# Feed-forward part boundaries: row-block sums made inside the part and kept in memory, all row low parts on VectorE, and the down product's first tile by feature blocks

## The chip, the cores and the metric

The kernel runs on one core of one Trainium2 chip. The metric is the device time of one execution in microseconds. The time before is a median of 2130.0 us.

## The reference, cut to what matters

One layer of a streaming encoder: `h = x + mixer(x)`, then the feed-forward block that the change is in. 2048 prompt rows and 64 sample rows go through it, 2112 in all.

```python
def block_out(x, pool_o, attn_o, w_out, norm_ffn, w_gate, w_up, w_down):
    h = x + jnp.concatenate([pool_o, attn_o], axis=-1) @ w_out
    hn = rms_norm(h, norm_ffn)
    return h + (jax.nn.silu(hn @ w_gate) * (hn @ w_up)) @ w_down
# D_MODEL = 1024, D_FF = 2816, everything float32
```

## The kernel before

The mixer takes the first 690 us or so; its end writes the normed rows, transposed, to `hn_d` and `h` to `h_d`, both in device memory. The feed-forward block then runs in **3 parts** of 704 rows. A part goes through **11 groups** of 256 features. A group G has two sets of products, set 2G for gate and set 2G + 1 for up, and one down product.

A set is a 2 x 2 block product by Strassen's scheme in Winograd's form: **seven products** m = 0 to 6, each of four 128-row pieces by 352 columns of rows. Its operands are blocks of the weights (four used as they are or summed by `weight_sum`, L1472) and blocks of the rows: `xs[0]`, `xs[3]`, `xs[6]` are three of the four blocks as loaded (b11, b21, b22), and `xs[1]`, `xs[4]`, `xs[2]`, `xs[5]` are sums, made in that order by `rows_sum` (L1499). For precision every operand is split into a high part (made on ScalarE: `rows_high` L1217, `high2` L1200 for weights of gate and up, `high1` L1206 for weights of down) and a low part (raw less high, on VectorE or GpSimd); each product is then three matmuls (L761, L763, L762: high by high, low by high, high by low). The raw data and the low part share their memory (`twin`), so a new raw block can be loaded only when the product that reads the old low part is done.

The seven products of a set share four PSUM banks. VectorE adds them up: `q7_sum` (needs product 1), `u2_sum` (product 2), `result_sum` 1 to 3 (products 4, 5, 6). TensorE's product 4 waits for u2, product 5 for q7, product 6 for the first result sum. `activations(s)` for the up set makes four blocks of activations, `RESULTS` = (feature half, row half) (0,0), (1,1), (1,0), (0,1): a product with silu(gate), its high part on ScalarE, its low part by `low_part` on VectorE (L1550), which counts `al_done`. The down product takes six row tiles j of 128 (the last 64) by two column halves, each over both feature halves c; `accumulate` (L1623) adds each of these 12 units from one of four PSUM banks into `h`, counting `d_free`.

TensorE's order inside a part is products(2G), down(G-1), products(2G+1). **At a part boundary** it is products(2G+1), down(G), then products(2G+2) with new rows. There:

- VectorE goes through `activations` of the last up set (with the sums and lows 0 to 2 of the next set's weights in between), then `accumulate`, which has the four `rows_sum` before its tiles 0 to 3 and row lows 0 and 2 before tiles 4 and 5; row lows 4 and 6 stand in `gate_sums` of the next set.
- GpSimd makes the lows of the last group's down weights in two pieces of 1024 columns (`low1`), then, once the last product is done, row lows 1, 3, 5 and weight lows 3 to 6 of the next set, all at L696.
- ScalarE makes weight highs 0 to 2 of the next set, then `high1`, the highs of the activations, then the seven row highs.
- SP loads b12 and b22 in group 1 into tiles of their own, b11 and b21 when products 0 and 3 of the last set are done, then the next weights, and stores the finished rows (`store_y`).

In `gate_sums` of a part's first set (`now`) the four weight sums of the next set stand after `u2_sum` and `result_sum(s, 1)`; elsewhere they are made in `accumulate` or `activations`. `down` begins with

```python
pe.wait_ge(w1_split, 2 * G + 2)
for j in range(PT_TILES):
    pe.wait_ge(al_done, 4 * G + (3 if PART * (j + 1) <= NB else 4))
```

so its first tile waits for three of the four low parts.

## Time and profile before

| | us |
|---|---|
| median of 3 timed runs | 2130.0 (2129.67 to 2130.1) |
| the profiled execution | 2127.32 |
| its span | 2125.5 |
| TensorE busy | 2083.9 (98%) |
| VectorE busy | 1291.6 (61%) |
| ScalarE busy | 886.5 (42%) |
| GpSimd busy | 787.5 (37%) |
| mean DMA rate over the span | 92 GB/s |

Engines are called PE (TensorE matmul), PEld (its weight loads), DVE (VectorE), ACT (ScalarE), POOL (GpSimd) and SP (the DMA queue's issuer). In a timeline row the columns are start, duration, engine, line of the kernel, operation, output and inputs with their shapes, count, and in brackets the idle time just before with what ended it. The duration of a matmul includes its passage through the array; the next one starts earlier than that. Where TensorE's idle time is given to "issue", the profile shows no releaser. A row that merges operations (x2) starts with the first of them.

### The profile page before, as it was taken

How to read it: one execution, taken by the hardware profiler on the slowest of the kernel's cores; microseconds unless marked ns; L12 is line 12 of the kernel's file. 1: busy time of each engine (PE TensorE's matmuls, PEld its weight loads, DVE VectorE, ACT ScalarE, POOL GpSimd, SP SyncE). 2: the span in 40 equal slices, each digit the busy share in tenths (PEclk: the TensorE clock that was granted, in tenths of full speed). 3: DMA queues.
4: the chain of work that ended last, by engine and by line, in shares of the span. 5: the costliest groups of instructions: out<-in, count | busy, mean ns of one | idle time of the engine just before them, and what ended most of it. 6: DMA issues, size and time to landing. Idle time of an engine off the chain costs nothing.

```text
span 2125.5 us, 33480 instructions
## 1 busy us (share of the span) xinstructions
PE 2083.9 (98%) x12486; PEld 1887.2 (89%) x12486; DVE 1291.6 (61%) x2068; ACT 886.5 (42%) x2149; POOL 787.5 (37%) x497
## 2 busy tenths in 40 slices
PE   7999999999999999999999999999998999999998
PEld 7888888887887899999997899999997899999997
DVE  5655555553123566666667766666768766666765
ACT  6666666653344533333334333333334333333331
POOL 0000000043333643544354643544355543544352
PEclk9999999999999999999999999999999999999999
DMA  6111111034664522222223432222223422222221
GB/s 187 32 38 41 41 40 37 26 110 141 212 220 142 174 89 78 80 80 68 73 79 118 158 101 71 75 80 80 71 70 126 149 68 73 79 80 75 71 74 74
DMA packets 236729, 195.59 MB, mean 92 GB/s; under 512 B 20749, under 2 KB 216122, under 8 KB 236570
## 3 DMA queue, kind: packets, MB, share of 16 engines
q1 hardware_dynamic: 236570, 193.46, 29.5%
q8 instruction: 101, 1.65, 0.3%
q14 instruction: 58, 0.48, 0.1%
HBM read 158.50 MB, written 35.03 MB: 91 GB/s over the span
## 4 chain that ended last, share of the span: by engine, by line
PE 91%; DVE 3%; issue 2%; ACT 2%; DMA 1%; SPq 1%; POOL 1%; DVEq 0%; ACTq 0%
PE ps L761 26%; PE ps L763 26%; PE ps L762 26%; PE ps L862 3%; PE ps L836 2%; PE ps L848 1%; PE ps L957 1%; PE ps L780 1%; DVE xs_lo L1504 1%; PE ps L959 1%; PE ps L824 1%; PE ps L955 1%; DVE xs_lo_raw L1499 1%; SPq L454 1%; PE ps L888 1%
## 5 line engine op out<-in xcount | busy, mean ns | idle before, releaser
L696 POOL TENSOR_TENSOR w_lo<-w_lo_raw,w_hi 128x512 fp32r<-128x512 f32 (+1 forms) x232 | 388.7, 1681 | 592.9 <-PE ps L763 413.7
L761 PE MATMUL ps<-xs_hi,w_hi 128*128 128x352 f32 x1848 | 597.1, 323 | 10.4 <-issue 3.9
L763 PE MATMUL ps<-xs_lo,w_hi 128*128 128x352 f32 x1848 | 597.3, 323 | 0.0
L761 PEld LDWEIGHTS ps<-xs_hi,w_hi 128*128 128x128 f32 x1848 | 347.5, 188 | 14.4 <-issue 13.0
L1623 DVE TENSOR_TENSOR h<-ps,h 128x512 f32<-128x512 f32 (+1 forms) x396 | 272.0, 688 | 134.2 <-PE ps L763 127.3
L763 PEld LDWEIGHTS ps<-xs_lo,w_hi 128*128 128x128 f32 x1848 | 350.6, 190 | 0.0
L762 PE MATMUL ps<-xs_hi,ws_lo 128*128 128x352 f32 x1056 | 339.3, 321 | 0.0
L696 POOL TENSOR_TENSOR ws_lo<-ws_lo_raw,w_hi 128x512 fp32r<-128x512 f32 x200 | 287.4, 1438 | 120.0 <-DVE ws_lo_raw L1472 76.3
L1200 ACT ACTIVATE w_hi<-ws_lo_raw 128x512 fp32r<-128x512 f32 x264 | 165.5, 627 | 336.3 <-DVE ws_lo_raw L1472 331.0
L761 PE MATMUL ps<-w_hi,act_hi 128*128 128x512 f32 x660 | 259.0, 392 | 10.1 <-issue 9.8
L762 PE MATMUL ps<-w_hi,act_lo 128*128 128x512 f32 x660 | 258.4, 391 | 0.0
L763 PE MATMUL ps<-w_lo,act_hi 128*128 128x512 f32 x660 | 258.2, 391 | 0.0
L762 PE MATMUL ps<-xs_hi,w_lo 128*128 128x352 f32 x792 | 255.4, 322 | 0.0
L761 PE MATMUL ps<-wg_hi,xt_hi 128*128 128x384 f32 (+3 forms) x612 | 219.3, 358 | 0.0
L763 PE MATMUL ps<-wg_lo,xt_hi 128*128 128x384 f32 (+3 forms) x612 | 216.2, 353 | 0.0
L762 PE MATMUL ps<-wg_hi,xt_lo 128*128 128x384 f32 (+3 forms) x612 | 215.9, 353 | 0.0
L762 PEld LDWEIGHTS ps<-xs_hi,ws_lo 128*128 128x128 f32 x1056 | 198.5, 188 | 0.0
L725 POOL CAST wu_hi<-wu_lo_raw 128x1024 fp32r<-128x1024 f32 x2 | 2.1, 1037 | 442.2 <-DMA wu_lo_raw<-in_w_out 442.2
L761 PEld LDWEIGHTS ps<-w_hi,act_hi 128*128 128x128 f32 x660 | 125.0, 189 | 36.2 <-issue 11.3
L762 PEld LDWEIGHTS ps<-xs_hi,w_lo 128*128 128x128 f32 x792 | 149.2, 188 | 1.2
L763 PEld LDWEIGHTS ps<-w_lo,act_hi 128*128 128x128 f32 x660 | 124.8, 189 | 26.3
L762 PEld LDWEIGHTS ps<-w_hi,act_lo 128*128 128x128 f32 x660 | 124.9, 189 | 24.7
(125 smaller groups left out, 3282.4 us busy)
## 6 DMA issues: line engine op xcount, KB each, us to landing
w_lo_raw<-in_w_gate SPq DMA_DIRECT2D x66, 512.0 KB, 5.1
w_lo_raw<-in_w_up SPq DMA_DIRECT2D x66, 512.0 KB, 5.1
w_lo_raw<-in_w_down SPq DMA_DIRECT2D x66, 512.0 KB, 4.1
xload<-in_x_prompt SPq DMA_DIRECT2D x16, 512.0 KB, 4.1
mix_d<-o_st SPq DMA_DIRECT2D x64, 128.0 KB, 1.8
xt_lo_raw<-mix_d SPq DMA_DIRECT2D x16, 512.0 KB, 6.5
wg_hi_raw<-in_x_prompt SPq DMA_DIRECT2D x16, 512.0 KB, 5.7
h_d<-wg_hi_raw SPq DMA_DIRECT2D x16, 512.0 KB, 2.8
```

Of the source, the lines that this page charges most:

```text
L454: sp.dma_start(dst, src, allow_slow_non_contiguous=True).then_inc(semaphore, 16)
L696: nc.gpsimd.tensor_tensor(lo, raw, hi.bitcast(F32), ALU.subtract).then_inc(done, 1)
L761: nc.tensor.matmul(out, s_hi, m_hi, start=first, stop=False, skip_group_check=partial)
L762: nc.tensor.matmul(out, s_lo, m_hi, start=False, stop=False, skip_group_check=partial)
L763: return nc.tensor.matmul(out, s_hi, m_lo, start=False, stop=final, skip_group_check=partial)
L780: last = nc.tensor.transpose(bank[:, rows * i:rows * (i + 1)], xn[0:rows, PART * k:PART * (k + 1)], ident[0:rows, 0:rows])
L824: last = nc.tensor.transpose(bank[:, rows * i:rows * (i + 1)], qn[0:rows, n % 2, PART * i:PART * (i + 1)], ident[0:rows, 0:rows])
L836: last = nc.tensor.matmul(ps[:, 4 + e, KEYS * c + k0:KEYS * (c + 1)], qt_sb[half, n % 2, c].rearrange("p j t -> p (j t)"), kt_sb[half, g, ...
L848: last = nc.tensor.transpose(ps[0:keys, 6 + col // 512, col % 512:col % 512 + PART], s_sb[:, n % 3, e, S_KEY + PART * w:S_KEY + PART * w + ...
L862: last = nc.tensor.matmul(out[:, :, CHUNK * c:CHUNK * (c + 1)], v_sb[k0:k1, value_slot(t) - 1 + own, HD * g:HD * (g + 1)], pt_sb[k0:k1, n ...
L1200: nc.scalar.activation(w2_hi[:, m], raw_of(s, m), ACT.Copy).then_inc(w2_high, 1)
L1623: nc.vector.tensor_tensor(out, ps[0:rows, di % 4, :], out, ALU.add).then_inc(d_free, 1)
```

## The change

Inside the part, the sums of the next part's row blocks are made two blocks at a time in two tiles, `turn_a` and `turn_b`: VectorE makes one at the end of `gate_sums` in each of groups 2, 4, 5 and 6, in place, and SP stores each to a new array `sums_d` in device memory. During the last set SP loads blocks 2 to 6 (three sums, b21, b22) into `xs_raw` as the products free them; blocks 0 and 1 stay in the turning tiles. All seven row lows of a later part are made on VectorE, 0 to 4 before tiles 1 to 5 of `accumulate`, 5 and 6 in `gate_sums`; row highs go in the order 0 to 6. GpSimd keeps weight lows 3 to 6 there, now after the last `al_done`. In the last group of each part `low1` is cut into four pieces of 512 columns, and weight high 2 of the next set goes behind `high1` on ScalarE. `down` takes its first tile by feature halves: both column halves with c = 0 after the first low part, then both with c = 1 after the third. In `gate_sums` of a part's first set the weight sums move: for part 0 the first of them goes ahead of `u2_sum`, for later parts behind row low 6, and the third behind `result_sum(s, 1)`.

The diff, cut to its core (renamed semaphores and the unchanged first part of the row sums are left out):

```diff
...
+            def next_rows(p, j):
+                a, b, done = turn_a[:, :, :], turn_b[:, :, :], 4 * (p - 1)
+                def store_sum(n, src):
+                    sp.wait_ge(x_sum, 4 * p + n + 1)
+                    sp.dma_start(sums_d[:, p - 1, n], src).then_inc(sums_stored, 16)
+                if j == 1:
+                    rows_stored(p)
+                    if p > 1:
+                        sp.wait_ge(xs_split_dve, 4 + PRODUCTS * (p - 2) + 2)
+                    load(a, rows_block(p, 0, 1), turn_a_loaded)
+                    load(b, rows_block(p, 1, 1), turn_b_loaded)
+                elif j == 2:
+                    store_sum(0, b)
+                elif j == 3:
+                    sp.wait_ge(sums_stored, 16 * (done + 1))
+                    load(b, rows_block(p, 0, 0), turn_b_loaded)
+                elif j == 4:
+                    store_sum(1, a)
+                    load(b, rows_block(p, 1, 1), turn_b_loaded)
+                elif j == 5:
+                    sp.wait_ge(sums_stored, 16 * (done + 2))
+                    store_sum(2, b)
+                    load(a, rows_block(p, 1, 0), turn_a_loaded)
+                elif j == 6:
+                    sp.wait_ge(sums_stored, 16 * (done + 3))
+                    store_sum(3, a)
+                    load(b, rows_block(p, 0, 0), turn_b_loaded)
+                elif j == 7:
+                    sp.wait_ge(sums_stored, 16 * (done + 4))
+                    load(a, sums_d[:, p - 1, 0], turn_a_loaded)
+            def load_blocks(p):
+                for m, src in ((2, sums_d[:, p - 1, 2]), (3, rows_block(p, 1, 0)), (4, sums_d[:, p - 1, 1]),
+                               (5, sums_d[:, p - 1, 3]), (6, rows_block(p, 1, 1))):
+                    sp.wait_ge(product_done, after_product(last_set(p), m))
+                    load(xs_raw[:, m], src, block_loaded[m])
...
+            def low1(G, cuts=1):
                 for c in range(2):
+                    for n in range(cuts):
+                        cols = slice(1024 // cuts * n, 1024 // cuts * (n + 1))
+                        low(w1_high, 2 * G + c + 1, w1_lo[:, c, cols], w1_raw[:, c, cols], w1_hi[:, c, cols], w1_split)
...
                 if j == GROUPS - 1:
-                    low1(G)
+                    low1(G, 2)
                     if p + 1 < PARTS:
-                        pool.wait_ge(product_done, after_product(2 * G + 1, PRODUCTS - 1))
-                        for rows, m in ((1, 1), (0, 3), (0, 4), (1, 3), (0, 5), (1, 5), (0, 6)):
-                            if rows:
-                                rows_low(p + 1, m)
-                            else:
-                                low2(2 * G + 2, m)
+                        pool.wait_ge(al_done, 4 * G + 4)
+                        for m in range(3, PRODUCTS):
+                            low2(2 * G + 2, m)
...
             def down(G):
-                pe.wait_ge(w1_split, 2 * G + 2)
-                for j in range(PT_TILES):
+                pe.wait_ge(w1_split, 2 * G + 2 + 2 * ((G + 1) // GROUPS))
+                for c in range(2):
+                    pe.wait_ge(al_done, 4 * G + (1, 3)[c])
+                    for nh in range(2):
+                        di = d_index(G, 0, nh)
+                        if c == 0 and di >= 4:
+                            pe.wait_ge(d_free, di - 3)
+                        cols = slice(512 * nh, 512 * (nh + 1))
+                        last = split_products(ps[:, di % 4, :], act_hi[:, c, 0:PART], act_lo[:, c, 0:PART],
+                                              w1_hi[:, c, cols], w1_lo[:, c, cols], c == 0, c == 1)
+                        if c == 1:
+                            last.then_inc(d_ready, 1)
+                for j in range(1, PT_TILES):
...
                 if G + 1 < NG:
-                    for m in range(3):
-                        high2(s + 1, m)
+                    high2(s + 1, 0)
+                    high2(s + 1, 1)
+                    if j < GROUPS - 1:
+                        high2(s + 1, 2)
                 high1(G)
+                if j == GROUPS - 1 and G + 1 < NG:
+                    high2(s + 1, 2)
...
+            def next_rows_sum(p, n):
+                a, b = turn_a[:, :, :], turn_b[:, :, :]
+                dve.wait_ge(turn_a_loaded, 16 * (3 * (p - 1) + (1, 1, 1, 2)[n]))
+                dve.wait_ge(turn_b_loaded, 16 * (4 * (p - 1) + (1, 2, 3, 3)[n]))
                 need(dve, x_sum, 4 * p + n)
+                out, other = (b, a) if n % 2 == 0 else (a, b)
+                nc.vector.tensor_tensor(out, out, other, ALU.subtract).then_inc(x_sum, 1)
...
                 q7_sum(s)
                 if now and p > 0:
-                    rows_low(p, 4)
+                    rows_low(p, 5)
+                elif now:
+                    weight_sum(s + 1, 0)
                 u2_sum(s)
+                if now and p > 0:
+                    rows_low(p, 6)
+                    weight_sum(s + 1, 0)
                 if now:
-                    if p > 0:
-                        rows_low(p, 6)
-                    for n in range(3):
-                        weight_sum(s + 1, n)
+                    weight_sum(s + 1, 1)
                 result_sum(s, 1)
                 if now:
+                    weight_sum(s + 1, 2)
                     weight_sum(s + 1, 3)
                 result_sum(s, 2)
                 result_sum(s, 3)
+                if p + 1 < PARTS and j in (2, 4, 5, 6):
+                    next_rows_sum(p + 1, (2, 4, 5, 6).index(j))
...
-                    if j < 4:
-                        if group < GROUPS - 1:
-                            weight_sum(2 * G + 3, j)
-                        elif p + 1 < PARTS:
-                            rows_sum(p + 1, j)
-                    elif group == GROUPS - 1 and p + 1 < PARTS:
-                        rows_low(p + 1, X_LOWS_DVE[j - 4])
+                    if j < 4 and group < GROUPS - 1:
+                        weight_sum(2 * G + 3, j)
+                    elif j > 0 and group == GROUPS - 1 and p + 1 < PARTS:
+                        rows_low(p + 1, j - 1)
```

## Rows read from the trace of the kernel before

**Rows 1.** Windows: length, busy PE, PEld, DVE, ACT, POOL, clock, DMA share, GB/s

```profile
1140.00:1190.00 50.00, 42.13 (x216) 37.47 (x216) 44.64 (x50) 22.41 (x31) 34.87 (x14) 0.93 0.44 146
...
1190.00:1620.00 430.00, 430.00 (x2405) 401.05 (x2404) 286.03 (x459) 147.53 (x266) 199.80 (x134) 1.00 0.28 85
```

**Rows 2.** Timeline of TensorE, one steady group: down, next products, next down

```profile
1076.28 0.40 PE L761 MATMUL ps<-w_hi,act_hi 128*128 128x512 f32 x1
...
1091.73 0.32 PE L761 MATMUL ps<-xs_hi,w_hi 128*128 128x352 f32 x1
...
1118.61 0.40 PE L761 MATMUL ps<-w_hi,act_hi 128*128 128x512 f32 x1
```

**Rows 3.** Timeline of TensorE, first part boundary

```profile
1147.34 0.32 PE L763 MATMUL ps<-xs_lo,w_hi 128*128 128x352 f32 x1
...
1152.00 0.77 PE L761 MATMUL ps<-w_hi,act_hi 128*128 128x512 f32 x1 [4.34 <-issue]
...
1171.89 0.40 PE L761 MATMUL ps<-xs_hi,w_hi 128*128 128x352 f32 x1 [1.77 <-issue]
...
1185.59 0.40 PE L761 MATMUL ps<-xs_hi,w_hi 128*128 128x352 f32 x1 [1.57 <-DVE sg L1527]
```

**Rows 4.** Timeline of TensorE, second part boundary and the last down product

```profile
1623.95 0.32 PE L763 MATMUL ps<-xs_lo,w_hi 128*128 128x352 f32 x1
...
1628.61 0.77 PE L761 MATMUL ps<-w_hi,act_hi 128*128 128x512 f32 x1 [4.33 <-issue]
...
1648.49 0.45 PE L761 MATMUL ps<-xs_hi,w_hi 128*128 128x352 f32 x1 [2.14 <-issue]
...
2102.94 0.32 PE L763 MATMUL ps<-xs_lo,w_hi 128*128 128x352 f32 x1
...
2104.36 0.47 PE L761 MATMUL ps<-w_hi,act_hi 128*128 128x512 f32 x1 [1.10 <-issue]
```

**Rows 5.** Timeline of VectorE, first part boundary

```profile
1144.30 1.86 DVE L1550 TENSOR_TENSOR act_lo<-aa,act_hi 128x352 fp32r<-128x352 f32 x1
...
1146.08 2.70 DVE L1540 TENSOR_TENSOR aa<-aa,sg 128x352 f32<-128x352 f32 x1
...
1151.38 0.53 DVE L1550 TENSOR_TENSOR act_lo<-aa,act_hi 128x352 fp32r<-128x352 f32 x1
...
1153.48 1.62 DVE L1499 TENSOR_TENSOR xs_lo_raw<-b 128x1408 f32<-128x1408 f32 x1
...
1166.83 1.28 DVE L1623 TENSOR_TENSOR h<-ps,h 128x512 f32<-128x512 f32 x2
...
1168.03 3.76 DVE L1504 TENSOR_TENSOR xs_lo<-xs_lo_raw,xs_hi 128x1408 fp32r<-128x1408 f32 x1
```

**Rows 6.** Timeline of GpSimd, weight lows inside the part and at the boundary

```profile
1120.53 1.29 POOL L696 TENSOR_TENSOR w_lo<-w_lo_raw,w_hi 128x512 fp32r<-128x512 f32 x1 [4.36 <-ACT w_hi L1200]
...
1142.89 5.50 POOL L696 TENSOR_TENSOR w_lo<-w_lo_raw,w_hi 128x1024 fp32r<-128x1024 f32 x2 [9.50 <-ACT w_hi L1206]
```

**Rows 7.** Timeline of ScalarE, first part boundary, the down weights' highs

```profile
1141.77 1.99 ACT L1206 ACTIVATE w_hi<-w_lo_raw 128x1024 fp32r<-128x1024 f32 x2
```

**Rows 8.** Windows again, the stretches at half clock after the two boundaries

```profile
1152.00:1157.20 5.20, 5.20 (x12) 4.10 (x13) 3.13 (x5) 3.66 (x4) 0.47 (x1) 0.50 0.00 0
...
1628.60:1631.50 2.90, 2.89 (x7) 2.35 (x8) 2.34 (x4) 2.28 (x3) 0.00 (x0) 0.50 0.01 3
```

**Rows 9.** Timelines of TensorE and VectorE, part 0's first two sets

```profile
701.82 0.32 PE L761 MATMUL ps<-xs_hi,w_hi 128*128 128x352 f32 x1
...
703.85 0.69 DVE L1472 TENSOR_TENSOR ws_lo_raw<-w_lo_raw 128x512 f32<-128x512 f32 x1 [3.10 <-DMA w_lo_raw<-in_w_up]
...
718.51 0.40 PE L761 MATMUL ps<-xs_hi,w_hi 128*128 128x352 f32 x1 [1.18 <-DVE u L1514]
```

**Rows 10.** DMA issues near the first boundary: KB each, median us to landing

```profile
xs_lo_raw<-hn_d SPq DMA_DIRECT2D x2, 704.0 KB, 4.9
...
w_lo_raw<-in_w_down SPq DMA_DIRECT2D x2, 512.0 KB, 3.7
```

More of the change, by code:

```diff
@@ L91 @@
 X_LOWS_POOL = (1, 3, 5)
+X_SUMS = (1, 4, 2, 5)
 def rows_of(t):
@@ L200, in build @@
         h_d = nc.dram_tensor("h_d", (TOKENS, D_MODEL), F32, kind="Internal").ap()
+        sums_d = nc.dram_tensor("sums_d", (PART, PARTS - 1, 4, HALF_K, NB), F32, kind="Internal").ap()
         ps = ctx.enter_context(nc.psum_tensor("ps", [PART, 8, 512], F32))
@@ L302, in build @@
         xs_loaded = sem("xs_loaded")
-        b12_loaded = sem("b12_loaded")
-        b22_loaded = sem("b22_loaded")
-        b11_loaded = sem("b11_loaded")
-        b21_loaded = sem("b21_loaded")
+        turn_a_loaded = sem("turn_a_loaded")
+        turn_b_loaded = sem("turn_b_loaded")
+        block_loaded = [sem(f"block_loaded{m}") for m in range(PRODUCTS)]
         w2_loaded = [sem(f"w2_loaded{i}") for i in range(2)]
@@ L442, in rows_raw @@
         def rows_raw(p, m):
-            return b22[:, :, :] if m == 6 and p > 0 else xs_raw[:, m]
+            if p > 0 and m < 2:
+                return (turn_b, turn_a)[m][:, :, :]
+            return xs_raw[:, m]
         def d_index(G, j, nh=0):
@@ L678, in _ @@
                     load_down(G)
-                if j == 1 and p + 1 < PARTS:
-                    load_second_halves(p + 1)
-                if j == GROUPS - 1 and p + 1 < PARTS:
-                    load_first_halves(p + 1)
+                if p + 1 < PARTS:
+                    next_rows(p + 1, j)
+                    if j == GROUPS - 1:
+                        load_blocks(p + 1)
                 if j == 0:
@@ L1210, in rows_high @@
                     act.wait_ge(product_done, after_product(last_set(p), m))
-                if m in (1, 4, 2, 5):
-                    act.wait_ge(x_sum, 4 * p + (1, 4, 2, 5).index(m) + 1)
-                elif p == 0:
+                    if m == 0:
+                        act.wait_ge(turn_b_loaded, 16 * 4 * p)
+                    elif m == 1:
+                        act.wait_ge(turn_a_loaded, 16 * 3 * p)
+                    else:
+                        act.wait_ge(block_loaded[m], 16 * p)
+                elif m in X_SUMS:
+                    act.wait_ge(x_sum, X_SUMS.index(m) + 1)
+                else:
                     act.wait_ge(xs_loaded, 16 * 4)
-                else:
-                    act.wait_ge({0: b11_loaded, 3: b21_loaded, 6: b22_loaded}[m], 16 * p)
                 nc.scalar.activation(xs_hi[:, m], rows_raw(p, m), ACT.Copy).then_inc(xs_high, 1)
@@ L1345, in _ @@
                 if j == GROUPS - 1 and p + 1 < PARTS:
-                    for m in X_HIGHS:
+                    for m in range(PRODUCTS):
                         rows_high(p + 1, m)
@@ L1479, in weight_low, with first_rows_sum @@
                     .then_inc(w2_split_dve, 1)
[L1481 to L1499 removed]
+            def first_rows_sum(n):
+                m = X_SUMS[n]
+                dve.wait_ge(xs_loaded, 16 * 4)
+                need(dve, x_sum, n)
+                a, b = ((6, 4), (4, 0), (6, 4), (3, 2))[n]
+                nc.vector.tensor_tensor(xs_raw[:, m], xs_raw[:, a], xs_raw[:, b], ALU.subtract).then_inc(x_sum, 1)
@@ L1501, in rows_low @@
             def rows_low(p, m):
-                dve.wait_ge(x_sum, 4 * p + (2 if m == 0 else 4))
-                dve.wait_ge(xs_high, PRODUCTS * p + X_HIGHS.index(m) + 1)
+                dve.wait_ge(xs_high, PRODUCTS * p + m + 1)
                 nc.vector.tensor_tensor(xs_lo[:, m], rows_raw(p, m), xs_hi[:, m].bitcast(F32), ALU.subtract)\
@@ L1664, in _ @@
                 if 9 <= i < 13:
-                    rows_sum(0, i - 9)
+                    first_rows_sum(i - 9)
                 elif i >= 13:
-                    rows_low(0, X_LOWS_DVE[i - 13])
+                    first_rows_low(X_LOWS_DVE[i - 13])
                 out_add(i, 0)
```

59 lines of the change are left out of this document (18 added, 41 removed).

## The prediction

> **What bounds the kernel now.** I read the windows by stretch first. Inside a part TensorE is busy 430.00 of 430.00 us; in the 50 us around a part boundary it is busy 42.13, while VectorE is busy 44.64 [rows 1]. So nothing inside a part can be gained, only lost, and the boundaries are short of VectorE and of what VectorE waits for. Next I read TensorE's timeline. One group takes 42.33 us (1118.61 - 1076.28), of which the down product takes 15.45 (1091.73 - 1076.28); the other 26.88 are 14 products of 1.92 [rows 2]. Eleven groups are 465.6 us. From the last matmul of part 0's products to that of part 1's it is 1623.95 - 1147.34 = 476.6, and to that of part 2's 2102.94 - 1623.95 = 479.0 [rows 3, 4]. So the **first boundary costs 11.0 us, the second 13.4**, and the last down product starts 1.3 us late (2104.36 against 2102.94 + 0.16). Together **25.7 us** are within reach of this change.
>
> Where they lie: after the last product of a part TensorE stands from 1147.5 to 1152.0; then it runs at half clock to 1157.2 (granted 0.50, 12 matmuls in 5.20 us, so 0.22 each at full clock and 2.6 us lost) [rows 3, 8]. It stands again before the next part's first product (1.77) and before that set's last product (1.57). The second boundary has the same 4.33, 2.9 us at half clock, and 2.14 before the first product [rows 4, 8].
>
> What ends the first stand: the down product waits for the third low part of the activations, done by VectorE at 1151.9. Two operations ahead of it on VectorE, with both sources in SBUF, took 1.86 and 2.70 us where 0.53 is the usual price [rows 5]; both ended just after one of the two 1024-wide operations that GpSimd ran from 1142.89 to 1148.39 [rows 6]. The sums and row lows show the same: a 1408-wide operation takes 1.62 alone and 3.76 beside GpSimd. Operations with a PSUM source don't stretch: two accumulates take 1.28 in the same stretch [rows 5].
>
> **The change part by part.** Times are those of the first boundary; the second has the same gap and gets the same.
>
> (1) Down's first tile by feature blocks. Its first six matmuls (1.3 us) wait for the first low part and the weights' lows only. On ScalarE the weights' highs go one operation ahead: they start as soon as the second weight high is done, about one product (1.9) earlier than now, at 1139.9 in place of 1141.77 [rows 7]. Their DMA is asked for when the down product before ends (1091.73 + 42.33 = 1134.1) and lands 3.7 us later [rows 10], so it does not hold them. GpSimd's four half pieces of 1.29 [rows 6] then start at 1141.1 and take turns with VectorE, one operation each: second weight low 1142.4 to 1142.9, sum 1144.2 to 1144.8, third low 1146.1 to 1146.7, first low part 1147.9 to 1148.4. VectorE loses about 3.8 us to them, against 1.3 + 2.2 = 3.5 now, so the third low part stays at 1151.9. TensorE starts the first piece at 1148.5, works to 1149.8, waits to 1152.0. **Left of the 4.5 us are 1.0 + 2.2 = 3.2 per boundary, 6.4 in all.** At the end of the kernel no pieces overlap the chain (VectorE there has little else), the first piece starts at once and covers the 1.3.
>
> A rule bears on this. GpSimd's two long operations made VectorE lose 1.34 and 2.17 us [rows 5, 6]. The Trainium skill ("SBUF — State Buffer", section "Who interferes with whom") says that a VectorE operation with two SBUF inputs and a GpSimd operation exclude each other, the second to issue blocking fully until the first is done. By it cutting an operation in two does not shorten what GpSimd holds; it offers VectorE four places to be held up instead of two. The trace agrees with the blocking; what it makes of the time is rival B.
>
> (2) Sums out of the boundary. Four sums (1.62 alone) leave the accumulates, and stand inside the part behind the gate results of groups 2, 4, 5 and 6. Price there: 1.6 of VectorE plus up to 1.29 for a GpSimd low that gets in behind it, then the weight sum 0.7: the first accumulate ends some 4.1 us after the down product's start. Four PSUM banks of 1.3 us each must be full before TensorE waits for it, 5.3 us: **hidden, 1.2 us to spare.** If the cover were gone: 8 sums x 1.6 = 13 us; a gain is excluded, since TensorE is busy 430 of 430 there. The DMAs behind them (per boundary four stores, seven loads of 704 KB, one to three in a group) stand on SP after the down weights; a load takes about 4.9 us [rows 10], and each is asked for some 20 us before its sum. SP's waits (a sum made, a store landed) are for things a group old; the next weight loads queue behind them without loss. Each could make a weight load land up to one load (4.9) later; the next weights are asked for at least half a group before use (21 us), and the down weights stand ahead on SP, so between 0 and nothing that TensorE sees: I take 0.
>
> (3) Row lows on VectorE, row blocks loaded late. Seven lows of 1.6 are 11 us, five between the accumulates; GpSimd keeps four weight lows of 1.29 there. VectorE is free at 1153.5, where its first sum starts now [rows 5]. Fourteen accumulates at 0.64 and five lows make 17, with 0.2 lost to turns, so it ends at about 1170.5. TensorE ends down at 1152.0 + 15.45 - 1.3 = 1166.1 and needs only the low that was made at 1156.4: **the 1.77 stand goes.** Its fifth product starts at 1173.8 and needs the u2 sum; VectorE does q7, the sixth low, then u2 (0.5 + 1.6 + 0.5, less the overlap of neighbours) by 1172.8: **1.0 us to spare**. The result sum for the seventh is at 1176.3, needed at 1177.7: the 1.57 goes too, and with it the second boundary's losses of this kind. Late is next the u2 sum. The row blocks: five DMAs, issued 1.92 apart from 1139.9; even one at a time at 4.9 us [rows 10] the last lands at 1164.4, and its low is wanted at 1172.8, after a high on ScalarE. Behind them on SP is the next set's weight load (two of 512 KB), then by 1171.5 at worst, wanted by 1168.6 on ScalarE and 1174.3 on VectorE: 0 to 3 us. I take 0, because the two row loads now overlap with other loads and still land in 4.9 [rows 10].
>
> (4) Clock. Falls came with stands of 4.34, 4.33 and 2.14 us, none with 1.77, 1.57 or 1.10 [rows 3, 4, 8]. What is left is 1.0 and 2.2 with 1.3 of work between: either. Bounds 0 and 5.2 for both boundaries (half of 5.2 us, twice); I take **one fall, 1.5**.
>
> (5) The first set of part 0 (a cost). VectorE's first weight sum for the next set now stands ahead of the u2 sum, and it waits for its weights' DMA: it starts at 703.85 after 3.10 us of waiting [rows 9]. u2 then comes at 705.0, and the fifth product, which starts at 701.82 now, waits for it: TensorE stands 3.3 us. The result sum comes before the last two weight sums, so a stand before the seventh product (1.2) goes; set 0 ends 2.0 later. Part of this is given back at 718.51, where TensorE now waits 1.18 for a chain behind a store of the last rows; that chain moves by about 1.25, since ScalarE's copy of these rows comes behind the high of the second weight sum, which a turn of GpSimd moves to 706.5. So **1.25 without a fall of the clock, 2.5 with one**; 3.3 lies between the 2.14 and 4.34 that came with falls: I take 2.5.
>
> **Sum.** 25.7 - 6.4 - 1.5 - 2.5 = 15.3 us less. Against the profiled execution (span 2125.5, time 2127.3) that is 2112.0; the median of the timed runs is 2.7 higher, 2130.0, and the forecast goes by it: **2114.7**.
>
> **Rivals.**
> A. VectorE falls behind in the next part's first set. If each of GpSimd's four weight lows stands before a row low, that is 5.2 us in place of the 0.2 of my schedule; u2 comes at 1177.8, 4.0 after it is needed, twice: 2114.7 + 8 = 2122.7. It decides from 1.0 us on. For it: the row low at 1168.03 took 3.76. Against: these four start together, before VectorE's first row low, and accumulates don't hold them up.
> B. The cut pieces hold up the activations: four times 1.29 = 5.2 before the third low part instead of 3.5, so 1.6 more per boundary, and the clock falls at both, 1.5 more: 2119.4. For it: GpSimd now starts while VectorE still has three operations with SBUF sources ahead of the chain. Against: the weight lows absorb those turns before product five is done.
> C. No change: the first piece moves early but VectorE's whole load decides, A at its worst with later waits of the same kind, some 6 us a boundary, with (5): 2127 to 2130.
> D. Slower: the in-part sums. If a turning block lands later than about 1.2 us past the end of the gate products, TensorE waits one for one, eight times. From 2.5 us each it is slower (20 us against 15.3 + 4.3); at 3 us 2138. Against: some 20 us between issue and need.
>
> **How the numbers follow.** Forecast 0.58 (2110 to 2119), A 0.20, B 0.10, C 0.07, D 0.05. Faster by over 0.2% (4.3 us, about what a measurement of this kernel tells from no change) are the first three: 0.87, same 0.08, slower 0.05. The low end has no fall of the clock and stands of 2 us: 2110. The high end takes in A: 2123. Outside are C, D and a little below.
>
> **What would show it.** Right: TensorE's timeline with two stands near 1.0 and 2.2 at a boundary, none before the next part's first product; 430 of 430 inside a part; a stand near 3.3 before the fifth product of part 0's first set, released by u2. Wrong: a stand before the fifth product of the next part (A), the third low part later than 4.4 after the last product (B), VectorE waiting for a turning block (D).

## The result and the profile after

| | before | after |
|---|---|---|
| median, us | 2129.84 (2127.88 to 2130.1, 4 runs) | 2108.99 (2108.55 to 2110.5, 4 runs) |
| profiled execution, us | 2127.32 | 2108.96 |
| its span, us | 2125.5 | 2107.1 |
| TensorE busy, us | 2083.9 | 2078.7 |
| VectorE busy, us | 1291.6 | 1286.7 |
| GpSimd busy, us | 787.5 | 764.3 |

After stands to before as 0.9906, 95% interval 0.9893 to 0.9918: **20.9 us faster, where 15.3 were forecast.** The time lies 1 us under the low end of the range.

Windows of the kernel after, with the columns of [rows 1]:

```profile
706.90:710.30 3.40, 3.40 (x15) 2.90 (x15) 1.81 (x3) 3.01 (x9) 2.20 (x2) 0.58 0.01 2
717.00:1140.00 423.00, 423.00 (x2360) 394.09 (x2359) 285.81 (x454) 145.19 (x261) 196.52 (x130) 1.00 0.33 101
1140.00:1190.00 50.00, 47.90 (x270) 44.37 (x269) 44.55 (x59) 24.78 (x36) 26.02 (x15) 1.00 0.72 242
1190.00:1610.00 420.00, 420.00 (x2342) 391.09 (x2341) 283.06 (x451) 143.31 (x259) 196.49 (x130) 1.00 0.32 96
1610.00:1660.00 50.00, 47.88 (x269) 44.35 (x269) 44.80 (x60) 26.14 (x38) 26.03 (x15) 1.00 0.75 251
```

TensorE works 47.90 of the 50 us around the first boundary, where it was 42.13 [rows 1], and its granted clock is 1.00 there, not 0.93. VectorE's load in that stretch is the same (44.55 against 44.64), although four sums have left it: three row lows came in from GpSimd, and the stretch holds more of the next set. The inside of the parts is still full (423.00 of 423.00, 420.00 of 420.00) with the eight sums in it. The only half clock left in the feed-forward block is the first row, in part 0's first set.

TensorE's timeline of after, its stands and the last matmul of each part's products, beside [rows 3, 4, 9]:

```profile
705.01 0.40 PE L794 MATMUL ps<-xs_hi,w_hi 128*128 128x352 f32 x1 [2.88 <-DVE u L1571]
...
1148.94 0.40 PE L794 MATMUL ps<-xs_hi,w_hi 128*128 128x352 f32 x1 [1.09 <-DVE aa L1584]
...
1150.77 0.32 PE L796 MATMUL ps<-xs_lo,w_hi 128*128 128x352 f32 x1
1150.93 0.39 PE L794 MATMUL ps<-w_hi,act_hi 128*128 128x512 f32 x1
...
1153.49 0.50 PE L794 MATMUL ps<-w_hi,act_hi 128*128 128x512 f32 x1 [1.01 <-DVE act_lo L1607]
...
1617.16 0.40 PE L794 MATMUL ps<-xs_hi,w_hi 128*128 128x352 f32 x1 [1.09 <-DVE aa L1584]
...
1619.00 0.32 PE L796 MATMUL ps<-xs_lo,w_hi 128*128 128x352 f32 x1
...
1621.72 0.50 PE L794 MATMUL ps<-w_hi,act_hi 128*128 128x512 f32 x1 [1.02 <-DVE act_lo L1607]
...
2085.93 0.32 PE L796 MATMUL ps<-xs_lo,w_hi 128*128 128x352 f32 x1
2086.09 0.40 PE L794 MATMUL ps<-w_hi,act_hi 128*128 128x512 f32 x1
```

The stand of 4.34 before the down product is gone, and so are all those before the next part's products (1.77, 1.57 and 2.14). What is left per boundary is 1.09 **before the last product of the part** (L1584 is the first result sum) and 1.01 before the second half of down's first tile. From the end of part 0's products to that of part 1's it is 1619.00 - 1150.77 = 468.23, then 2085.93 - 1619.00 = 466.93. Against the 465.6 of eleven full groups that is 2.6 and 1.3 lost; the first boundary's stand before the last product lies ahead of the first mark and costs another 1.3 (the difference between the two). Together **5.2 us are still lost at the boundaries.** The last down product follows its products without a gap (2086.09 after 2085.93).

VectorE and GpSimd at the first boundary of after, beside [rows 5, 6]:

```profile
1143.28 1.67 DVE L1533 TENSOR_TENSOR ws_lo<-ws_lo_raw,w_hi 128x512 fp32r<-128x512 f32 x1
1144.88 1.77 DVE L1527 TENSOR_TENSOR ws_lo_raw<-w_lo_raw,ws_lo_raw 128x512 f32<-128x512 f32 x1
...
1147.01 1.35 DVE L1533 TENSOR_TENSOR ws_lo<-ws_lo_raw,w_hi 128x512 fp32r<-128x512 f32 x1
1148.28 0.51 DVE L1584 TENSOR_TENSOR aa<-ps,q 128x352 f32<-128x352 f32 x1
1148.71 1.16 DVE L1607 TENSOR_TENSOR act_lo<-aa,act_hi 128x352 fp32r<-128x352 f32 x1
...
1152.91 0.53 DVE L1607 TENSOR_TENSOR act_lo<-aa,act_hi 128x352 fp32r<-128x352 f32 x1
...
1167.27 1.61 DVE L1561 TENSOR_TENSOR xs_lo<-xs_lo_raw,xs_hi 128x1408 fp32r<-128x1408 f32 x1
...
1173.70 0.52 DVE L1571 TENSOR_TENSOR u<-ps,p 128x352 f32<-128x352 f32 x1
```

```profile
1143.08 6.41 POOL L729 TENSOR_TENSOR w_lo<-w_lo_raw,w_hi 128x512 fp32r<-128x512 f32 x4 [7.58 <-ACT w_hi L1253]
...
1161.81 2.76 POOL L729 TENSOR_TENSOR ws_lo<-ws_lo_raw,w_hi 128x512 fp32r<-128x512 f32 x1
```

The four pieces take turns with four VectorE operations of weights and activations, which take 1.67, 1.77, 1.35 and 1.16 where 0.5 to 0.7 is usual; the chain to the third low part (1152.91) runs undisturbed after that. Among the accumulates it is GpSimd that is held up (2.76 for a 512-wide low that takes 1.29 alone, [rows 6]); VectorE's first row low takes 1.73, the other six keep their 1.6.

### The profile page after: what moved, and what is told of

It reads as the page before. It is cut to its first block, busy times and chain, and to the rows that moved or that the text cites. A ratio compares the mean times of both kernels' runs of the same rounds, so it can differ in the third digit from the quotient of the medians.

```text
span 2107.1 us, 33497 instructions
## 1 busy us (share of the span) xinstructions
PE 2078.7 (99%) x12486; PEld 1885.2 (89%) x12486; DVE 1286.7 (61%) x2074; ACT 886.4 (42%) x2149; POOL 764.3 (36%) x497
## 4 chain that ended last, share of the span: by engine, by line
PE 94%; ACT 2%; DVE 2%; issue 1%; DMA 1%; SPq 1%; DVEq 0%; ACTq 0%
PE ps L794 27%; PE ps L796 27%; PE ps L795 27%; PE ps L895 3%; PE ps L869 2%; PE ps L881 1%; PE ps L1004 1%; PE ps L813 1%; PE ps L1006 1%; PE ps L1002 1%; PE ps L857 1%; ACT s_sb L1180 1%; SPq L460 1%; PE ps L912 1%; PE ps L921 0%
```

## Experiments

Two questions were open: what each part of the change is worth, and where the 5.6 us beyond the forecast come from. Where profiles are compared, spans are counted from the four transposes that end the mixer (699.56 in after, 699.1 to 701.6 in the others), since that start differs between executions of any of these kernels.

### The two main parts, each without the other

**e10: the sums alone.** The kernel after with all but the sums undone (row lows 1, 3 and 5 on GpSimd again; the down product, its weights' pieces and highs, and the place of part 0's first weight sum as before). Three small things stay as in after: row low 4 comes among the accumulates, the third weight sum of a first set stands behind its first result sum, and GpSimd waits for the last low part. The core of the edit:

```diff
...
-                for c in range(2):
-                    pe.wait_ge(al_done, 4 * G + (1, 3)[c])
...
+                for j in range(PT_TILES):
...
-                    elif j > 0 and group == GROUPS - 1 and p + 1 < PARTS:
-                        rows_low(p + 1, j - 1)
+                    elif j in (1, 2, 4) and group == GROUPS - 1 and p + 1 < PARTS:
+                        rows_low(p + 1, {1: 0, 2: 2, 4: 4}[j])
```

> The changed kernel with everything undone but the sums: they are made inside the part and stored; the down product's first tile, the pieces and the order of the down weights, row lows 1, 3 and 5 on GpSimd and the first set stand as in the kernel before. Theory 1, two bounds one behind the other (TensorE's stand until the third low part, then VectorE's sums): the sums alone take away only what lies behind the down product, 1.8 + 1.6 and 2.1 + 1.0 us of stands; the first stands of about 4.4 us and the falls of the clock after them stay, and the last down starts 1.1 late: 12 to 15 of the 25.7 us stay, so 11 to 14 less than before, 2117 to 2120. The down part alone gained 4, both together 23 with the first set as before; so the two would add up to 15 to 18, and 5 to 8 come only from having both. Theory 2, the parts add up: 23 - 4 = 19 less than before, 2111.5.

Measured: 2118.63 us (2116.81 to 2119.32) against 2129.23, 0.9949 [0.9932, 0.9965]: 10.6 less. TensorE's stands from the first boundary on, all of them:

```profile
1152.60 0.77 PE L798 MATMUL ps<-w_hi,act_hi 128*128 128x512 f32 x1 [4.35 <-issue]
...
1625.31 0.51 PE L798 MATMUL ps<-w_hi,act_hi 128*128 128x512 f32 x1 [4.35 <-issue]
...
2093.88 0.47 PE L798 MATMUL ps<-w_hi,act_hi 128*128 128x512 f32 x1 [1.09 <-issue]
```

Everything behind the down product is gone, the front is untouched. Theory 1 holds; theory 2's 2111.5 would be 0.9917, outside the interval.

**e9: the down product alone.** The kernel before with the first tile by feature halves, the four pieces and the earlier highs:

```diff
...
-                for j in range(PT_TILES):
+                for c in range(2):
+                    pe.wait_ge(al_done, 4 * G + (1, 3)[c])
...
-                    low1(G)
+                    low1(G, 2)
...
-                    for m in range(3):
-                        high2(s + 1, m)
+                    high2(s + 1, 0)
+                    high2(s + 1, 1)
...
+                if j == GROUPS - 1 and G + 1 < NG:
+                    high2(s + 1, 2)
```

> The kernel before with the down product's part of the change alone: first tile by feature halves, four pieces of the down weights' lows, their highs one operation earlier. Sums and row lows as before. My theory: the stand of 4.5 us at each boundary becomes 2.5, the clock does not fall there (2.6 and 1.4), the last 1.3 goes: 9 less at the front; the stands before the next part's first, fifth and seventh product grow, since VectorE is not done earlier: some 4 given back, 2125. Rival (the down product's part makes most of the gain, the rest was covered): 2114.

Measured: 2126.75 us (2123.33 to 2128.46, 11 runs) against 2130.57, 0.9982 [0.9974, 0.9991]: 3.8 less, nearer to the theory (2125) than to the rival (2114). TensorE at its first boundary, without the smaller stands that follow:

```profile
1147.75 0.40 PE L763 MATMUL ps<-xs_hi,w_hi 128*128 128x352 f32 x1 [1.10 <-DVE aa L1544]
1152.30 0.50 PE L763 MATMUL ps<-w_hi,act_hi 128*128 128x512 f32 x1 [1.02 <-DVE act_lo L1567]
1163.49 0.47 PE L763 MATMUL ps<-w_hi,act_hi 128*128 128x512 f32 x1 [1.38 <-DVE h L1640]
1167.36 0.47 PE L968 MATMUL ps<-w_hi,act_hi 128*128 128x512 f32 x1 [0.91 <-DVE h L1640]
1171.51 0.63 PE L763 MATMUL ps<-xs_hi,w_hi 128*128 128x352 f32 x1 [2.06 <-issue]
```

The front is that of after to 0.01 us, and then it is given back: with the sums still between the accumulates TensorE now waits for VectorE inside the down product (1.38, 0.91), again before the next part (2.06, with 0.52 as the granted clock from 1171.5 to 1174.9), and before the fifth and the seventh product of its first set (1.25 and 0.94). So the two parts remove two bounds that stand one behind the other. Alone they give 3.8 and 10.6; together, with part 0's first weight sum where it was before (e1 below), 23.0.

**e2: everything but the down product's new tile.**

```diff
-                for c in range(2):
-                    pe.wait_ge(al_done, 4 * G + (1, 3)[c])
...
-                for j in range(1, PT_TILES):
+                for j in range(PT_TILES):
```

> The changed kernel with the down product's first tile as before, both feature halves of a column half together. My theory: 1.36 us of matmuls no longer stand ahead of the third low part: 1.3 more at each boundary and 1.3 at the end, 2112.9; each fall of the clock that the longer stand of 2.5 us brings adds up to 1.7, so up to 2116.3. Rival (VectorE's load after the down product decides, and an earlier start of it is given back): 1.3 from the end alone, 2110.3.

Measured: 2115.74 us (2114.76 to 2117.89) against 2130.53, 0.9934 [0.9921, 0.9946], in the span forecast for it. TensorE before down at the second boundary (the first has 2.44):

```profile
1624.10 0.77 PE L794 MATMUL ps<-w_hi,act_hi 128*128 128x512 f32 x1 [2.43 <-issue]
```

Each is 1.4 longer than the 1.0 of after; the clock fell at the second (granted 0.55 from 1624.1 to 1627.5), and the last down starts 1.1 late again. Two times 1.4, one fall of 1.5 and 1.1 are 5.4; the medians differ by 6.7, the profiles from the mixer's end by 4.9. In part 0's first set this execution stands 3.23 and keeps its clock (granted 1.00), where after lost it behind 2.88.

### The details of the down weights

**e3: two pieces of 1024 columns,** otherwise as after.

```diff
-                    low1(G, 2)
+                    low1(G)
...
```

> The changed kernel with GpSimd's lows of the down weights in two pieces of 1024 columns again, not four of 512, but still started early. My theory: each piece of about 2.4 us holds up one weight operation of VectorE, the first result sum comes about 2.3 us later and the stand before the seventh product grows by that; the third low part comes 1.2 later: 2.4 more in all, 2111.4. Rival B of the prediction (four pieces hold VectorE up in four places, so cutting costs): 1.6 a boundary less, 2105.8.

Measured: 2112.61 us (2110.58 to 2113.34), 0.9917 [0.9903, 0.993]. VectorE, and TensorE before the last product:

```profile
1144.17 2.78 DVE L1533 TENSOR_TENSOR ws_lo<-ws_lo_raw,w_hi 128x512 fp32r<-128x512 f32 x1
1146.88 2.87 DVE L1527 TENSOR_TENSOR ws_lo_raw<-w_lo_raw,ws_lo_raw 128x512 f32<-128x512 f32 x1
...
1151.36 0.40 PE L794 MATMUL ps<-xs_hi,w_hi 128*128 128x352 f32 x1 [2.63 <-DVE aa L1584]
```

Rival B is turned round; its 2105.8 would be 0.9884, outside the interval. Two long turns hold VectorE 4.3 us (2.78 and 2.87 where 0.69 is usual), four short ones 3.4, and both long turns lie ahead of the first result sum; of four short ones the last falls behind it. So cutting the pieces saves 1.5 us per boundary at the last product and costs 1.0 and 0.7 at the second half of down's first tile, where only 0.36 is left here, at the second boundary: 1.4 in all. With the longer stand the clock falls at the first boundary (granted 0.55 from 1152.2 to 1155.7, 1.6 us). The medians differ by 3.6, the profiles from the mixer's end by 1.7: this execution, too, keeps its clock in part 0's first set, behind a stand of 2.91. The trace agrees with the blocking that the Trainium skill states ("SBUF — State Buffer", section "Who interferes with whom"); what it adds is that the place of a turn among VectorE's operations decides what it costs TensorE.

**e5: the weights' highs in their old place** on ScalarE, behind the third high of the next set.

```diff
-                    high2(s + 1, 0)
-                    high2(s + 1, 1)
-                    if j < GROUPS - 1:
-                        high2(s + 1, 2)
+                    for m in range(3):
+                        high2(s + 1, m)
                 high1(G)
-                if j == GROUPS - 1 and G + 1 < NG:
-                    high2(s + 1, 2)
```

> The changed kernel with ScalarE's order of before at the end of a part: third weight high ahead of the down weights' highs, so that GpSimd's four pieces start 1.9 us later. My theory: the stand before the seventh product (1.1) goes, but the pieces now hold up the activations; the third low part comes 0.6 later, the weights' lows are done at 1.3 us after the products, so the stands sum to 3.2 in place of 2.5 a boundary: 2110.5, and up to 1.7 more for each fall of the clock. Rival (the early start only costs the seventh product its stand): 2.2 less, 2106.8.

Measured: 2111.15 us (2109.02 to 2112.38), 0.9909 [0.9896, 0.9923]; as the first theory had it; the rival's 2106.8 would be 0.9889, just outside. TensorE at its first boundary:

```profile
1153.41 0.50 PE L794 MATMUL ps<-w_hi,act_hi 128*128 128x512 f32 x1 [1.79 <-POOL w_lo L729]
1155.46 0.50 PE L794 MATMUL ps<-w_hi,act_hi 128*128 128x512 f32 x1 [0.40 <-DVE act_lo L1603]
```

The stand before the last product is gone, but down's first piece waits for GpSimd's lows: 1.79 + 0.40 in place of 1.09 + 1.01, as good as the same, with one fall of the clock more (at the second boundary). From the mixer's end it takes 1.9 more than after, 1.7 of it that fall. So the earlier highs are worth a fall of the clock in some executions, and else nothing that can be told: of the four timed runs two took 2109.0 and 2110.3 at a mean granted clock of 0.998, two 2112.0 and 2112.4 at 0.996.

### Row lows on VectorE, and the slack of the sums

**e6: row lows 1, 3 and 5 of a later part on GpSimd again,** otherwise as after.

```diff
-                        for m in range(3, PRODUCTS):
-                            low2(2 * G + 2, m)
+                        for rows, m in ((1, 1), (0, 3), (0, 4), (1, 3), (0, 5), (1, 5), (0, 6)):
+                            if rows:
+                                low(xs_high, PRODUCTS * (p + 1) + m + 1, xs_lo[:, m], rows_raw(p + 1, m), xs_hi[:, m], xs_split_pool)
+                            else:
+                                low2(2 * G + 2, m)
...
```

> The changed kernel with three of a later part's seven row lows on GpSimd again (blocks 1, 3, 5, mixed with the weight lows as before). My theory: GpSimd's pieces of 3.2 us hold up VectorE's row lows, a low of block 0 or 2 takes 3 to 4.7 us as before, and stands of some 2 us come back before the next part's first set's products: 4 to 7 more, 2113 to 2116. Rival A (seven row lows are VectorE's limit, so giving three away helps or does nothing): 2109 or less.

Measured: 2110.41 us (2108.72 to 2111.52), 0.9906 [0.9893, 0.992], the ratio of after. Its only stands at the first boundary:

```profile
1149.31 0.40 PE L798 MATMUL ps<-xs_hi,w_hi 128*128 128x352 f32 x1 [1.08 <-DVE aa L1586]
1153.86 0.50 PE L798 MATMUL ps<-w_hi,act_hi 128*128 128x512 f32 x1 [1.02 <-DVE act_lo L1609]
```

My theory for this part, 4 to 7 us, falls. The collisions come as expected (a row low of VectorE takes 3.48 at 1159.33, one of GpSimd 4.63 at 1165.19), but no stand comes back before the next part's products. With the sums gone, it makes no difference that these runs can tell which engine makes the row lows; from the mixer's end the profiles differ by 0.7.

**e7: each sum inside the part made twice as long,** by a second operation of the same width (the maximum of the tile with itself).

```diff
...
-                nc.vector.tensor_tensor(out, out, other, ALU.subtract).then_inc(x_sum, 1)
+                nc.vector.tensor_tensor(out, out, other, ALU.subtract).then_inc(x_sum_once, 1)
+                dve.wait_ge(x_sum_once, 4 * (p - 1) + n + 1)
+                nc.vector.tensor_tensor(out, out, out, ALU.max).then_inc(x_sum, 1)
```

> The changed kernel with every sum inside the part followed by one more VectorE operation of the same width (the maximum of the tile with itself, 1.6 us), eight in all. Theory 1, the sums are hidden behind the four PSUM banks of the next down product, with up to 2 us to spare in the profile of the changed kernel: the second operation costs 0 to 0.9 us at each place, 0 to 7 us in all, I say 3: 2112. Rival 1, there is no slack (what the sums take is already all that fits): 1.6 each, 13 us: 2122. Rival 2, there is much more slack than four banks: no change, 2109.

Measured: 2110.33 us (2108.88 to 2110.69) against 2129.23, 0.9908 [0.9893, 0.9922]; from the mixer's end 0.3 more than after. VectorE in group 2:

```profile
782.39 1.61 DVE L1552 TENSOR_TENSOR turn_b<-turn_b,turn_a 128x1408 f32<-128x1408 f32 x1
784.04 1.62 DVE L1554 TENSOR_TENSOR turn_b<-turn_b 128x1408 f32<-128x1408 f32 x1
...
786.18 1.28 DVE L1685 TENSOR_TENSOR h<-ps,h 128x512 f32<-128x512 f32 x2
```

The first accumulate ends at 786.8; down's fifth unit needs its bank at 787.2. Even doubled the sums are hidden, with 0.4 us left, and all eight take 1.61 to 1.62 us: no GpSimd low gets in ahead of them. I had expected 3 us lost (2112); the time is that of the rival with more slack.

### The clock

**e4: the kernel before with TensorE kept busy.** In front of the down product at a part boundary, 17 matmuls of the 128 x 128 identity with itself into a bank that down then overwrites (34 in the trace, two for each). They and the wait for that bank are all that is added.

```diff
                 if G % GROUPS == 0:
+                    pe.wait_ge(d_free, d_index(G - 1, 0) - 3)
+                    for _ in range(17):
+                        nc.tensor.matmul(ps[:, 0, 0:PART], ident[:, :], ident[:, :], start=True, stop=True)
                     down(G - 1)
```

> The kernel before with 17 idle matmuls of 128 x 128 (some 3.7 us) between the last products of parts 0 and 1 and the down product, into a bank that the down product overwrites; they take part in no result. It measures what the half clock costs by itself. My theory: the clock no longer falls at the two down products (2.6 and 1.4 us of half clock in the profile of before), part of it is given back at the stand before the next part's first product, which VectorE sets: 2 to 4 us less than before, 2126 to 2128. Rival (VectorE decides the whole boundary): no change.

Measured: 2124.5 us (2122.83 to 2125.75) against 2130.57, 0.9971 [0.9961, 0.9982]: 6.1 less, more than forecast. Windows behind the two down starts, beside [rows 8]:

```profile
1154.20:1159.40 5.20, 5.20 (x23) 4.30 (x24) 4.64 (x7) 3.67 (x4) 0.46 (x1) 1.00 0.01 4
1630.10:1633.10 3.00, 2.98 (x13) 2.49 (x14) 2.44 (x4) 2.29 (x3) 0.00 (x0) 1.00 0.01 3
```

In the same 5.2 us there are 23 matmuls where there were 12 [rows 8]. But the clock is not all that differs. VectorE and GpSimd meet in another order too; the row lows that set out together at the first boundary:

```profile
1168.46 1.61 DVE L1507 TENSOR_TENSOR xs_lo<-xs_lo_raw,xs_hi 128x1408 fp32r<-128x1408 f32 x1
...
1168.46 4.70 POOL L696 TENSOR_TENSOR xs_lo<-xs_lo_raw,xs_hi 128x1408 fp32r<-128x1408 f32 x1
```

VectorE's three row lows ahead of u2 take 1.61 + 3.45 + 2.59 = 7.7 us, where it is 7.0 at the first boundary of before's first profile and 10.1 in its second (e11 below). Counted as in the prediction, each boundary now costs 10.3, against 11.0 at that first boundary and 13.4 at the others. So 6.1 is what the filling was worth with what it did to that order; how much of it is the clock alone is not shown. After leaves no stand over 1.1 at the boundaries and has no half clock there.

### The first set, and a better version

**e1: the first weight sum of part 0 behind u2 again,** as before, the rest as after.

```diff
-                elif now:
-                    weight_sum(s + 1, 0)
                 u2_sum(s)
+                if now and p == 0:
+                    weight_sum(s + 1, 0)
```

> The changed kernel with one thing undone: in part 0's first set the first weight sum of the next set stands behind the u2 sum again. My theory: the 2.88 us stand before the fifth product and the half clock that follows it go, the old stands of about 1.2 come back in part, and everything after starts 2.1 us earlier: 2106.9 against 2109.0. Rival (the chain behind the store of the last rows decides the start of part 0 anyway): no difference, 2109.0.

Measured: 2107.53 us (2106.71 to 2108.5) against 2130.53, 0.9894 [0.988, 0.9907]. The stand before the fifth product is gone and with it the half clock; 2.12 stand in the second set instead, behind the chain that the prediction named at 718.51:

```profile
719.47 0.40 PE L794 MATMUL ps<-xs_hi,w_hi 128*128 128x352 f32 x1 [2.12 <-DVE u L1571]
```

From the mixer's end it takes 2.0 less than after: that is the price of this edit.

**e8: e1 with two further moves.** In part 0's second set u2 goes ahead of the weight sum and low 0; at a boundary the third weight low goes behind the last low part of the activations.

```diff
-                if more:
+                if more and s > 1:
                     weight_sum(s + 1, 0)
                     weight_low(s + 1, 0)
                 u2_sum(s)
+                if s == 1:
+                    weight_sum(s + 1, 0)
+                    weight_low(s + 1, 0)
...
                 act_product(G, 0)
-                if more:
+                late = more and (s + 1) % (2 * GROUPS) == 0
+                if more and not late:
                     weight_low(s + 1, 2)
...
                 low_part(G, 3)
+                if late:
+                    weight_low(s + 1, 2)
```

> The changed kernel with three moves: the first weight sum of part 0's first set behind u2 again; in part 0's second set u2 ahead of the first weight sum, which waits for a DMA; at a boundary the third weight low behind the last low part of the activations. My theory: the stands of 2.9 in the first set and of 2.1 in the second go, and the stand before the seventh product (1.1 at each boundary) goes with most of the third low part's lateness, while u2 of the next part's first set still comes in time: 2.1 + 2 + 2.4 less, 2102.5. Rival (the weight low is late then and VectorE falls behind in the next set): only the 4 us of part 0, with as much lost at the boundaries as won, 2105 or more.

Measured: 2107.24 us (2106.0 to 2107.94), 0.9891 [0.9876, 0.9906]: no gain over e1 that can be told, and 4.7 above what I had expected. TensorE at its first boundary:

```profile
1152.16 0.49 PE L794 MATMUL ps<-w_hi,act_hi 128*128 128x512 f32 x1 [1.70 <-DVE act_lo L1607]
```

The stand before the last product is gone, but the one before the second half of down's first tile grew from 1.01 to 1.70: the chain to the third low part, not the order ahead of it, is the bound. Nor did the move in part 0 help: the 2.12 of e1 became 1.60 and 1.05 before two later products. By the medians e1 and e8 are the fastest versions, some 1.5 us under after.

### What the first profile of before had hidden

**e11: the kernel before, unchanged, profiled once more.**

> The kernel before, unchanged, for a second profile. Theory 1, what set its first profiled execution (2127.3) below its median (2130) is the clock: where it falls at the boundaries and in the mixer differs from execution to execution; the second profile shows longer stretches at half clock, with the stands of TensorE at the boundaries the same within 0.3 us, and a mixer that ends 0 to 2 us later. Rival, the stands differ: another length of wait before the down product or before the next part's first set.

Measured: 2130.65 us, span 2128.9, 3.4 more than the first profile. TensorE:

```profile
1148.21 0.32 PE L763 MATMUL ps<-xs_lo,w_hi 128*128 128x352 f32 x1
1152.87 0.77 PE L761 MATMUL ps<-w_hi,act_hi 128*128 128x512 f32 x1 [4.33 <-issue]
1172.75 0.40 PE L761 MATMUL ps<-xs_hi,w_hi 128*128 128x352 f32 x1 [2.01 <-issue]
1178.58 0.40 PE L761 MATMUL ps<-xs_hi,w_hi 128*128 128x352 f32 x1 [1.74 <-issue]
1183.90 0.40 PE L761 MATMUL ps<-xs_hi,w_hi 128*128 128x352 f32 x1 [1.23 <-DVE u L1514]
...
1627.26 0.32 PE L763 MATMUL ps<-xs_lo,w_hi 128*128 128x352 f32 x1
```

Part 0's end to part 1's is 479.05 here, 13.4 over eleven groups; in the first profile it was 476.6, 11.0 over. The mixer's end is 0.7 later; that and the 2.4 are nearly all of the 3.4. The stands differ: behind the start of the down product they sum to 5.9 here (2.01, 1.74, 1.23, 0.94) and to 3.5 in the first profile (1.77, 0.19, 1.57), which is the 2.4. So my theory (the clock alone) falls, and the rival holds. Where it parts, in the first profile, VectorE and GpSimd:

```profile
1172.91 1.61 DVE L1504 TENSOR_TENSOR xs_lo<-xs_lo_raw,xs_hi 128x1408 fp32r<-128x1408 f32 x1
...
1172.90 4.72 POOL L696 TENSOR_TENSOR xs_lo<-xs_lo_raw,xs_hi 128x1408 fp32r<-128x1408 f32 x1
```

and in the second:

```profile
1173.77 4.70 DVE L1504 TENSOR_TENSOR xs_lo<-xs_lo_raw,xs_hi 128x1408 fp32r<-128x1408 f32 x1
...
1173.76 3.23 POOL L696 TENSOR_TENSOR xs_lo<-xs_lo_raw,xs_hi 128x1408 fp32r<-128x1408 f32 x1
```

Two row lows of 1408 columns set out within 0.01 us of each other. Once VectorE's went through and GpSimd's took 4.72; once it was the other way round and VectorE took 4.70, 3.1 more. The first profile of before was the lucky one at this boundary; its second boundary (13.4 lost) and both of the second profile were not (at the second boundary VectorE's took 4.64 and 4.65; in the second profile the last products end at 2106.25, 478.99 after part 1's: 13.4 again).

## Why the prediction was right and where it failed

The direction, the two bounds and their order were right; the size was 5.6 us short (20.9 against 15.3), and the range missed by 1. Step by step:

**The baseline, and the offset to the median: this step failed, and it is the largest.** The prediction put 25.7 us within reach by one profiled execution and carried the 2.7 between that execution and the median over to after, as if it lay outside the change. By the second profile 13.4 + 13.4 + 1.3 = 28.1 are in reach; the 2.4 more came from a tie between two row lows at the boundary, which the change takes apart. In after the profiled execution (2108.96) and the median (2108.99) are the same. The low end of the range, 2110, already had no fall of the clock and shorter stands than the 5.2 that are left, so what lies below it is due to this step. The two profiles show the two outcomes; that the timed runs of before (2126.72 to 2133.71 over the batches) spread for this reason is only argued.

**(1) The stands left: mis-sized and misplaced.** 6.4 were forecast, 5.2 are left. The sequence of turns was drawn up rightly: the same four operations of VectorE lose to them. What was overlooked is that the first result sum stands behind three of the turns and that the last product waits for that sum, although the kernel's description says so. So TensorE stands 1.1 before the last product, not 1.0 and 2.2 after it, and down's first piece starts at once. The turns cost VectorE 1.0 + 1.1 + 0.7 + 0.6 = 3.4 (by the rows of VectorE above), not 3.8, so the third low part came a little earlier too. The last down's 1.3 went, as forecast.

**(4) The clock: 1.5 forecast, nothing measured** at the boundaries. The bounds were 0 and 5.2, and the value between them was taken because 2.2 seemed to be left in one piece; the longest stand there is 1.1. In e2, e3 and e5, with stands of 2.4, 2.6 and 1.8, one boundary of two loses its clock.

**(5) The first set: 2.5 forecast, 2.0 measured** (after against e1), with the stand (2.88 against 3.3), its fall of the clock and the part given back in the second set all there. That the clock falls was not certain: e2 and e3 stand 3.23 and 2.91 at the same place and keep it.

**(2) The sums: right.** Hidden, no loss in 843 us inside the parts. The 1.2 to spare was too small by the 1.29 of a GpSimd low that never comes in (e7): some 2 us.

**(3) Row lows on VectorE: right in its forecast, wrong in its weight.** No stand before the next part's products, u2 in time at 1173.70; but e6 shows that the removal of the sums is what does it, and the choice of engine nothing that can be told.

With the measured terms the sum closes: 28.1 - 5.2 - 2.0 = 20.9, as between the medians. Between the profiles, from the mixer's end, it gives 25.7 - 7.2 = 18.5 against the first of before, where 18.5 was measured, and 20.9 against the second, where it was 21.3. Against the forecast: 2.4 from the baseline, 1.2 from the stands, 1.5 from the clock, 0.5 from the first set.

**Rivals.** A and its lag of VectorE did not come: among the accumulates GpSimd's lows are held up (2.76), VectorE's by 0.1 once. B is refuted by e3, and its sign did not come: the third low part is done at 1153.44, 2.5 after the last product (3.6 without that product's own stand), not over 4.4. C is what e9 shows for half of the change: the front gained and 2127 all the same. D did not come: no turning block landed late, by the full windows inside the parts.

## What to carry to other kernels

When two engines bound a stage one behind the other, one edit alone shows little (3.8 and 10.6 here) and both together more than their sum (23.0): cost the second bound with the first removed. Before a time is worked out from one profile, look for ties between engines that block each other: two rows that start within 0.01 us of each other, one stretched, tell that another execution may be longer, and that difference is part of what an edit of this place can gain. When operations are put in a new order, look up for each of them who waits for it, also for those that the edit doesn't name.

## What was not expected of the hardware

- Which of two colliding operations is stretched can differ between executions of one kernel: 1.61 and 4.72 us in one, 4.70 and 3.23 in the other.
- 17 idle matmuls of 128 x 128 in a stand of 4.3 us kept TensorE's clock at the higher of its two levels behind it (granted 1.00 in place of 0.50). Before was 6.1 us faster with them, though part of that may be the other order in which row lows met.
- The same stand was followed by half clock in one execution and not in another: in part 0's first set 2.88 us (after) by a granted 0.58 over 3.4 us, 2.91 (e3) and 3.23 (e2) by 1.00.
- Beside VectorE's alternation of accumulates from PSUM and row lows from SBUF, three of GpSimd's four lows took 2.7 us in place of 1.29, while VectorE's row lows lost 0.1 once and else nothing (1.61 against 1.62).
